# Attention: the order of a head's projection units, and the place of one bank's normalization

**Profile.** The page is one execution under the profiler, slowest core; times in us unless marked ns, Lnnn a source line. Parts: engine busy times, 40 slices in busy tenths (PEclk is TensorE's granted clock), DMA queues, the critical chain, the costliest instruction groups (busy, mean ns, idle before and its releaser), DMA issues.

```text
span 1789.0 us, 30030 instructions; the slowest of 8 cores (1779.2 to 1789.0 us)
## 1 busy us (share of the span) xinstructions
PE 1677.0 (94%) x9455; PEld 831.8 (46%) x9632; DVE 1272.3 (71%) x2048; ACT 996.5 (56%) x1719; POOL 178.5 (10%) x233
## 2 busy tenths in 40 slices
PE   5999999999999999999888889888799999999996
PEld 1454445444444444444456564655344444444442
DVE  4366426539995299954887876887689982699836
ACT  3742384238882088833355651666569960588713
POOL 0011101100000000010222220221000000000000
PEclk8999999999999999999999999999899999999998
DMA  8545544722222222151112223222022222222305
GB/s 216 106 61 89 98 84 65 122 39 36 36 33 37 46 46 36 29 114 18 19 42 47 55 51 69 52 58 58 1 48 36 33 33 37 47 47 33 50 9 188
DMA packets 45545, 103.99 MB, mean 58 GB/s; under 512 B 3728, under 2 KB 16016, under 8 KB 44752
## 3 DMA queue, kind: packets, MB, share of 16 engines
q0 software_dynamic: 23040, 68.17, 24.0%
q1 hardware_dynamic: 22352, 33.90, 6.0%
HBM read 159.59 MB, written 10.62 MB: 95 GB/s over the span
## 4 chain that ended last, share of the span: by engine, by line
PE 81%; DVE 8%; issue 5%; DMA 3%; ACT 2%; DVEq 0%; POOL 0%; ACTq 0%; SPq 0%; POOLq 0%
PE pb L713 17%; PE pair L713 17%; PE pair L733 10%; PE pb L733 7%; PE pair L640 6%; PE pair L675 4%; PE pair L626 4%; PE pb L789 3%; PE pb L830 2%; DMA mrep2d<-maskrows 2%; PE pb L626 2%; PE pb L890 2%; PE pb L593 2%; DVE r L1291 2%; PE pb L675 2%
## 5 line engine op out<-in xcount | busy, mean ns | idle before, releaser
L713 PE MATMUL pb<-yT,wslot 128*128 128x512 bf16 x1380 | 310.0, 380 | 2.5 <-DVE yT L1178 0.9
L713 PE MATMUL pair<-yT,wslot 128*128 128x512 bf16 x1380 | 309.8, 380 | 1.5
L1246 DVE SCALAR_TENSOR_TENSOR tu<-au,cst,tu 128x512 f32<-128x512 f32 x352 | 266.4, 757 | 16.4 <-ACT tu L1008 4.2
L1246 DVE SCALAR_TENSOR_TENSOR tg<-ag,cst,tg 128x512 f32<-128x512 f32 x352 | 265.9, 755 | 5.3 <-ACT tg L1008 4.9
L1053 ACT ACTIVATE pT<-pair 128x1024 bf16<-128x1024 f32 (+1 forms) x160 | 150.0, 939 | 149.9 <-PE pair L866 147.0
L713 PEld LDWEIGHTS pb<-yT,wslot 128*128 128x128 bf16 x1408 | 137.5, 98 | 168.0 <-issue 2.4
L713 PEld LDWEIGHTS pair<-yT,wslot 128*128 128x128 bf16 x1408 | 137.6, 98 | 166.2
L1413 POOL DMA_DIRECT2D wslot<-wts x148 | 83.3, 563 | 1215.4 <-PE pb L713 621.8
L924 ACT ACTIVATE sqb<-hT 128x512 bf16<-128x512 f32 x132 | 77.5, 622 | 212.8 <-DVE hT L1254 86.6
L1003 ACT ACTIVATE ag<-pair 128x512 f32<-128x512 f32 x88 | 52.5, 597 | 149.8 <-PE pair L713 149.3
L733 PE MATMUL pair<-actT,wslot 128*128 128x512 bf16 x603 | 134.4, 380 | 0.7
(11 more groups left out here) (137 smaller groups left out, 2388.3 us busy)
## 6 DMA issues: line engine op xcount, KB each, us to landing
wslot<-wts POOLq DMA_DIRECT2D x84, 512.0 KB, 6.2
wslot<-wts POOLq DMA_DIRECT2D x40, 256.0 KB, 4.1
wslot<-wts POOLq DMA_DIRECT2D x24, 352.0 KB, 4.9
hT<-xT SPq DMA_DIRECT2D x8, 1024.0 KB, 9.5
mrep<-maskrows SPq DMA_DIRECT2D x16, 384.0 KB, 9.0
outT<-hT SPq DMA_DIRECT2D x3, 2048.0 KB, 7.0
mrep<-maskrows SPq DMA_DIRECT2D x8, 512.0 KB, 8.5
wxd<-wts POOLq DMA_DIRECT2D x8, 352.0 KB, 8.2
```

The lines of the kernel that those rows point to most:

```text
L713: mm = e.matmul(pb[bank], lhsT=wu[:, k, b, :], rhs=yT[:, k, ts(tt)], start=k == 0, stop=k == 7)
L1246: e.scalar_tensor_tensor(out=t[:, i, :], in0=a[:, lo:lo + 512], scalar=cw(l, chunk, k), in1=t[:, i, :], op0=ALU.mult, op1=ALU.add).then_in ...
```

**Starting point.**

| what | value |
|---|---|
| time, median of 3 runs | 1811.65 us (1798.05 to 1983.77) |
| profiled execution: its time, and its span on the slowest core | 1790.57 us, 1789.0 us |
| TensorE busy over the span (PE) | 1677.0 us, 94% |
| VectorE busy (DVE) | 1272.3 us, 71% |
| ScalarE busy (ACT) | 996.5 us, 56% |
| GpSimd busy (POOL) | 178.5 us, 10% |
| chain of work that ended last | PE 81%, DVE 8%, issue 5%, DMA 3%, ACT 2% |
| windows from 880 to 1280 us, per 50 us | PE 40.90 to 45.69, DVE 31.61 to 43.38 busy |

**Reference program.**

```python
qkv = (h @ w_qkv).reshape(B, S, 3, N_HEADS, HEAD_DIM)
q = rope(qkv[:, :, 0], pos)
k = rope(qkv[:, :, 1], pos)
v = qkv[:, :, 2]
...
k_mean = jnp.mean(kb.astype(jnp.float32), axis=3)          # mean key of each block
gate = jnp.einsum('bhsd,bhnd->bhsn', q.astype(jnp.float32), k_mean)
gate = jnp.where(past[None, None], gate, NEG_INF)
_, sel = lax.top_k(gate, n_sel)                             # n_sel = 3
...
p = jax.nn.softmax(jnp.concatenate([s_sel, s_own], axis=-1), axis=-1).astype(qc.dtype)
# output = p_sel @ v_sel + p_own @ v_own, then @ w_o
```

**Change tried.** The units of heads 1 to 7 are made in another order: the four key tiles (0 to 3), then value (8 to 11) and query units (4 to 7) in turn. Chunks are dealt to steps as before, so the last half of the twelve units falls into steps 0, 2, 3, 5, 6, 8, 10, 12, 13, 15, 17 and 19. The key means on ScalarE follow the value units 0 and 1. VectorE normalizes bank x = 1 of a finished query tile in the tile's last step, ahead of the next step's mask, where it stood in the next step's turn ahead of the mask after that. At a head's end it stands behind the next head's first mask. Head 0's own units keep their order.

```diff
 FIRST_UNITS = (8, 9, 10, 0, 1, 2, 4, 3, 5, 6, 7, 11)
-OTHER_UNITS = (0, 1, 8, 2, 3, 9, 4, 5, 10, 6, 7, 11)
+OTHER_UNITS = (0, 1, 2, 3, 8, 4, 9, 5, 6, 7, 10, 11)
...
-    return {4: range(0, 4), 5: range(4, 8)} if h == 0 else {9: range(0, 4), 5: range(4, 8)}
+    return {4: range(0, 4), 5: range(4, 8)} if h == 0 else {8: range(0, 4), 9: range(4, 8)}
...
         for h in HEADS:
             for i in range(NS):
+
                 done = bank_done_before(h, i)
-                if done and not (h == 4 and i == 0):
+                if done and done[2] == 0:
                     dve_normalize(e, *done)
                 after = step_ahead(h, i, 1)
                 if after:
+                    done = bank_done_before(*after)
+                    if done and done[2] == 1 and i < NS - 1:
+                        dve_normalize(e, *done)
                     dve_masks(e, *after)
+                    if done and done[2] == 1 and i == NS - 1 and h != 3:
+                        dve_normalize(e, *done)
                 if h < 7 and i == 17:
                     dve_gates(e, h + 1)
                 for c in chunks_in(h, i):
```

**Outcome.** New time over old: 0.9898, so faster.

| | before | with the change |
|---|---|---|
| time, median | 1806.21 us | 1777.96 us |
| ratio to before, 95% interval | | 0.9898 [0.9867, 0.9929] |
| span of the profiled execution | 1789.0 us | 1775.4 us |

The change made the kernel about 1% faster by the ratio, some 18 us of 1800. In some executions, before and with the change, the cores of one half of the chip, or of both, ran longer at a lower clock; the medians of the table hold such executions and the ratio leaves them out, so that it is not the quotient of the two medians. The profiled span fell by 13.6 us, at almost the same busy times. First the page of the kernel after: its span, TensorE's busy time, the shares of the chain that ended last, and the group of the value products.

What follows compares the result with a forecast made beforehand. The prediction took TensorE to bound the attention stage, with VectorE behind it. Its terms, 8 + 7 + 3 - 4 - 2 = 12 us (0.7%), from a base near 1802 us gave 1790 us, range 1773 to 1808.

Steps and rivals of the forecast that it cites:

- The normalized output: Attention stage, step 6: second bank's normalization, moved in front of the mask, falls into the DMA wait; 8 of 9.9 us off.
- the strongest way to a slower kernel: Step 6's mask waits for step 5's value products, the rotation behind is late; about 2 us lost in seven heads, 1815 us.
- The rotated query: Change of heads: query tiles 0 and 1, read by next head's first scores, finish two steps earlier; 7 of 8.6 us off.
- Fewer rotations among masks: Last query tile: fewer rotations meet its masks, so TensorE waits less for a masked tile; 3 of 9.2 us off.
- Mask rows that land when they land: Step 6: mask rows land when their DMA ends, so time saved ahead of it partly returns as waiting; minus 4 us.
- Key tile 3 behind normalization and mask: Last key tile's rotation now follows normalization and mask, and key means bunch up on ScalarE; minus 2 us.

**Why the forecast of about 0.7% was right, and which terms were not.**

The forecast was 1790 us, a gain of 12 us from about 1802 us; measured were 1777.96 us, a ratio of 0.9898 [0.9867, 0.9929], or some 18 us of 1800. Direction and rough size were right, in good part by luck: of the three gains that were added up, one was worth half, one nothing, and one came by another way and was larger, and what TensorE's clock gave had no term.

Most of what follows compares the time of two heads (heads 4 and 5) on a core whose clock did not fall in them: 86.65 us before, 82.81 us with the whole change. A head has 20 steps.

**Main cause.** The order of the units made the kernel faster: alone, with the normalization as before, it reached a ratio of 0.9888 [0.9808, 0.9968]; the moved normalization alone reached 0.9968 [0.9919, 1.0018], which is not clear of no change. And in the order, it was the rotation of query tile 2 that left step 10 for step 8. With the four key tiles first and query tiles 0 and 1 as late as before, the two heads took 84.27 us; with query tile 2 put back to step 10 they took 86.45 us, so that 2.18 of the 3.84 us hang on this move. Nothing else moved but the value tile it changes places with, and the half of the key means that follow that tile. At step 10 the rotation stands ahead of both normalizations of its query tile and of the first mask of the next, and its sum on GpSimd runs beside that mask, which takes 1.50 in place of 0.68 us; TensorE waits for it. At step 8 it costs next to nothing: steps 8 to 10 of head 4 took 5.22 us with it and 5.16 us before.

The spans of the fastest core agree, as medians over the executions that these ratios count: 1778.2 us before, 1778.6 us with the normalization alone and 1779.3 us with only query tiles 0 and 1 earlier, but 1769.9 us with the whole change, 1769.7 us with the order alone and 1770.3 us with key tiles first and query tiles 0 and 1 late. With query tile 2 put back it was 1777.3 us, in one execution.

**The normalized output, 8 of 9.9 us.** The forecast took most of TensorE's wait for it as gained. The wait went, down to 1.0 us, but that was not its worth. With the normalization moved alone, two heads got 1.09 us shorter (86.65 to 85.56 us), or 1.09 x 7/2 = 3.8 us over seven. Steps 6 and 7, where the forecast saw the gain, took as long as before (5.22 and 5.17 us in head 4): TensorE waited there for a bank that a rotation still read, 0.80 us a head, which is the wait that the forecast had named as the strongest way to a slower kernel, at a loss of about 2 us a head beyond the gains. The gain fell at steps 12 and 13 (4.12 to 3.53 us). On top of the new order the move brought 1.29 us in the two heads (84.10 to 82.81 us), since that order had put a rotation in front of it; that is 4.5 us over seven heads, and the last head took 4.4 us of it back (below). The 9.9 us were also those of the slowest core; on core 1, where the clock held in heads 0 to 6, the wait was 6.1 us.

What the forecast had no term for is the clock. In step 6 of heads 0 to 6, over the eight cores, it fell seven times before and seven times with the order alone; with the normalization alone it fell six times there and in step 5, and with both parts once. That is one execution of each. So the clock nearly held with both parts together and with neither alone; why is open.

**The rotated query, 7 of 8.6 us.** This step failed. The wait did go, and it was worth nothing: with only the last query tiles made two steps earlier, the two heads took 86.66 us, as before, and with the key tiles first the same move brought 0.17 us (84.27 to 84.10 us). The forecast took a wait that ends for time that is gained. The rotations had moved between other masks, and TensorE waited there (4.9 in place of 2.5 us for masked tiles, 1.9 in place of 0.3 us for the gate's mask).

**Fewer rotations among masks, 3 of 9.2 us.** The forecast had fewer rotations meet the masks of the last query tile. That did not happen: the last query tile kept its three rotations. The tile before it lost that of key tile 3, but this alone gave nothing (the 86.45 us above), and what gained was the rotation that stayed in it and moved ahead, 2.18 us in two heads or 7.6 us over seven. The total of this wait stayed at 9.2 us because two moves cancel in it: in the two heads it was 2.5 us before (at steps 8 and 12), nothing with the key tiles first and the old end of the order, and 2.3 us with the whole change (at steps 15 and 17), where query tiles 0 and 1 are now rotated beside the last masks.

**Mask rows that land when they land, minus 4 us.** The forecast let TensorE lose this time waiting for the mask at step 6. With the whole change that shows on core 5 alone, where TensorE waited 2.9 us for a mask in one step and the clock fell; on the seven other cores the longest such wait was 0.6 us (0.8 to 1.7 us before). The last head lost time by another way, and that it was 3.4 us is luck. Head 7 has no next head whose units would fill TensorE's time, and it grew from 51.0 to 54.4 us (median of the cores), up to 58.0 us on one. The order alone left it at 50.0 us; the moved normalization alone made it 54.5 us. There the output sums, for which TensorE waits, come to stand behind the normalization, the DMA and the mask. With these sums put first, it took 51.5 us.

**Key tile 3 behind normalization and mask, minus 2 us.** The wait is seen: TensorE's wait for banks that a rotation still reads grew from 1.8 to 6.7 us. It was no loss with the whole change, where steps 6 and 7 of a head took 4.35 us in place of 5.17 us. What the key means on ScalarE cost was not measured apart; no wait of TensorE for them stands in the list.

Added up on a core whose clock held, seven heads gained 3.84 x 7/2 = 13.4 us and the last head lost 3.4 us: 10 us, near the forecast's 12 by terms that are not its own.

**What to carry to other kernels.**

A wait in the list is a place, not a price: two of the three waits of this forecast ended and brought little, because the work that they waited for only moved. Nor is an engine's busy time a price: VectorE was busy for 70.69 us with query tile 2 at step 10 and for 71.42 us with it at step 8, and the first took 2.18 us longer. Judge a new order of the same work by the length of a stretch that holds all of it, such as a whole head, on a core whose clock did not fall. When a normalization moves in front of a mask, look at what else stands behind it in that engine's program, and at the last round, in which there is no other work to cover the wait.

**What the runs showed of the hardware.**

A mask on VectorE takes longer while GpSimd adds the halves of a rotation, and the profile shows that as busy time, not as a wait. In heads 4 and 5 on core 6, the same 20 masks took, before:

```profile
L1335 DVE TENSOR_TENSOR pT<-pT,mrep 128x1024 bf16<-128x1024 bf16 x20 | 20.7, 1061 | 0.0
```

and after:

```profile
L1335 DVE TENSOR_TENSOR pT<-pT,mrep 128x1024 bf16<-128x1024 bf16 x20 | 17.5, 898 | 0.7 <-ACT pT L1053 0.7
```

The means are 1061 and 898 ns, and a mask beside which no sum runs takes 0.68 us. These 3.2 us (20.7 to 17.5) cover all of the 2.86 us by which VectorE's busy time in that stretch fell (72.65 to 69.79).

Which of the two is longer goes by which starts first. Over the eight heads on core 6, before, 28 of these masks started while a sum ran on GpSimd; they took 1.49 to 1.79 us and ended 0.55 us behind the sum. In 21 other cases the mask started first, 0.29 us ahead; it took 0.68 us, and the sum took 1.52 us in place of 1.27 us. The Trainium skill, in SBUF — State Buffer, section Who interferes with whom, says that a VectorE instruction with two SBUF inputs contends with a GpSimd instruction that reads SBUF, and that the order of issue decides which of two such instructions is blocked. The trace agrees: with query tile 2 rotated at step 10, the mask behind it, which took 1.50 us, started 0.32 us behind the sum on GpSimd (1132.05 and 1131.73 us) and ended at 1133.55 us, 0.55 us after the sum had ended. With the whole change 14 masks were the longer one, in place of 28. What that costs depends on the place: with query tile 2 at step 8 or at step 10, 12 of the 40 masks of two heads, causal ones included, started behind a sum, and the second took 2.18 us longer.

TensorE's clock differed between cores of one execution of one program. Before, it fell in steps 6 of heads 1 and 3 on core 6, where TensorE had idled 1.21 and then 2.27 us in the second of them, and not in those steps on core 1, which idled 2.14 us in the first and 0.60 us in the second; heads 0 to 6 took 344.0 us on the one and 335.7 us on the other. With the whole change they took 321.8 and 323.6 us. Part of the gain of the slowest core is therefore the clock's. How much may be read, as an estimate, from the spans of the cores in the executions that the ratios count: the fastest core gained 8.3 us (medians of 1778.2 and 1769.9 us, 18 executions before and 3 with the change), the slowest 19.9 us (1795.7 and 1775.8 us). The difference holds the clock and the mask rows that land late on some cores, and no run here tells the two apart.
